# A hybrid mLSTM / Fourier / SwiGLU layer: the Fourier branch folded by symmetry and kept on chip, and the barriers around it removed

**Profiler page.** How to read it: one execution, slowest core, us unless ns; L and a number is a source line. 1 busy time by engine, 2 the same in 40 slices (tenths; PEclk the granted TensorE clock), 3 DMA queues, 4 the chain that set the end, 5 groups by cost and what they waited for, 6 DMA issues and landing times.

```text
span 5509.0 us, 85137 instructions; the slowest of 8 cores (5449.7 to 5509.0 us)
## 1 busy us (share of the span) xinstructions
PE 4865.8 (88%) x25573; PEld 2411.6 (44%) x25573; DVE 2270.6 (41%) x4292; ACT 1298.9 (24%) x2097; POOL 494.9 (9%) x589
## 2 busy tenths in 40 slices
PE   6888999999998988199778199999999999899998
PEld 1353454644644647044333044444444444344443
DVE  1553223233232110055578255555555555122444
ACT  1443233242332110000366222222222222000000
POOL 1201011011110101100231000000000000000000
PEclk8999999999999999599899599999999999999997
DMA  9447447175463323966565533333333342545662
GB/s 249 162 74 81 54 69 96 28 105 70 61 83 65 98 61 112 185 139 134 181 203 166 138 61 65 65 65 66 65 65 65 65 87 55 220 143 180 226 195 86
DMA packets 557976, 604.36 MB, mean 110 GB/s; under 512 B 104928, under 2 KB 486752, under 8 KB 541136
## 3 DMA queue, kind: packets, MB, share of 16 engines
q0 software_dynamic: 260112, 215.06, 26.2%
q1 hardware_dynamic: 282000, 332.21, 20.3%
q10 hardware_dynamic: 15408, 51.65, 2.6%
HBM read 618.24 MB, written 161.01 MB: 141 GB/s over the span
## 4 chain that ended last, share of the span: by engine, by line
PE 75%; DMA 10%; DVE 7%; issue 2%; ACT 2%; POOL 1%; another core or an unknown queue 1%; SPq 1%; DVEq 0%; ACTq 0%; POOLq 0%
PE ps L1628 28%; PE ps L1691 14%; PE ps L643 9%; PE ps L849 6%; DMA wad<-w_ada 3%; PE ps L1049 2%; PE ps L861 2%; DVE stats L1440 2%; PE ps L1223 2%; PE ps L1226 2%; PE ps L1336 2%; PE ps L1340 1%; PE ps L407 1%; DMA sga<-sg_d 1%
## 5 line engine op out<-in xcount | busy, mean ns | idle before, releaser
L1628 PE MATMUL ps<-h2T,wu 128*128 128x512 bf16 x7040 | 1522.4, 379 | 0.0
L1628 PEld LDWEIGHTS ps<-h2T,wu 128*128 128x128 bf16 x7040 | 689.6, 98 | 832.5 <-issue 3.6
L1691 PE MATMUL ps<-wd,zb 128*128 128x512 bf16 x3520 | 786.4, 388 | 32.9 <-DMA zb<-z_d 32.9
L643 PE MATMUL ps<-hT,wbuf 128*128 128x512 bf16 x2560 | 600.7, 390 | 0.0
L1576 ACT ACTIVATE cbuf<-ps,cvT 128x512 f32<-128x512 f32 x440 | 341.6, 776 | 1074.5 <-PE ps L1628 1074.5
L1691 PEld LDWEIGHTS ps<-wd,zb 128*128 128x128 bf16 x3520 | 350.6, 100 | 468.6 <-issue 116.7
L1582 DVE SCALAR_TENSOR_TENSOR cbuf<-ps,cvT,cbuf 128x511 f32<-128x511 f32 x352 | 263.6, 749 | 461.4 <-ACT cbuf L1576 461.4
L849 PE MATMUL ps<-hT,wbuf 128*128 128x512 bf16 x1600 | 354.7, 382 | 33.3 <-DMA wbuf<-w_in 21.4
L643 PEld LDWEIGHTS ps<-hT,wbuf 128*128 128x128 bf16 x2560 | 249.6, 100 | 285.5 <-issue 30.8
L1387 PE MATMUL ps<-wout,mxt 128*128 128x512 bf16 x1280 | 299.0, 397 | 27.9 <-issue 26.7
L1585 DVE SCALAR_TENSOR_TENSOR cbuf<-ps,cvT,cbuf 128x511 f32<-128x511 f32 x352 | 263.9, 750 | 37.4 <-DVE cbuf L1582 0.9
(11 more groups left out here) (207 smaller groups left out, 4731.1 us busy)
## 6 DMA issues: line engine op xcount, KB each, us to landing
zb<-z_d SPq DMA_DIRECT2D x80, 704.0 KB
wu<-w_up POOLq DMA_DIRECT2D x44, 1024.0 KB, 43.9
wch<-w_ada SPq DMA_DIRECT2D x16, 2048.0 KB
wbuf<-w_in POOLq DMA_DIRECT2D x128, 256.0 KB, 6.6
wad<-w_ada POOLq DMA_DIRECT2D x128, 256.0 KB, 4.5
z_d<-zs SPq DMA_DIRECT2D x44, 640.0 KB
wdb_d<-w_down POOLq DMA_DIRECT2D x44, 512.0 KB, 11.4
sg_d<-sgs SPq DMA_DIRECT2D x160, 128.0 KB
```

The costliest lines, as they stand in the source:

```text
L643: S.op(PE, lambda e, k=k: e.matmul(PS[b][:, :], lhsT=wb[:, k, jj * 128:(jj + 1) * 128], rhs=hT[:, k, tb * 512:(tb + 1) * 512], start=(k == ...
L1628: S.op(PE, lambda e, k=k, b=b, tb=tb, wq=wq, jj=jj: e.matmul(PS[b][:, :], lhsT=wus[wq][:, k, jj * 128:(jj + 1) * 128], rhs=h2T[tb][:, k, : ...
L1691: S.op(PE, lambda e, jl=jl, jg=jg, bk=bk, qq=qq: e.matmul(PS[bk][:, :], lhsT=zb_[u % 2][jp][:, jl, ti * 128:(ti + 1) * 128], rhs=wd[jp][:, ...
```

**Old kernel.**

| what | value |
|---|---|
| times of 3 runs | 5490.24, 5668.59, 5811.6 us |
| profiled execution | 5510.52 us, span of its slowest core 5509.0 us |
| spans of the 8 cores | 5449.7 to 5509.0 us, granted clock 0.940 to 0.948 |
| busy: TensorE, VectorE, ScalarE, GpSimd | 88%, 41%, 24%, 9% of the span |
| chain that ended last | TensorE 75%, DMA 10%, VectorE 7% |
| HBM | read 618.24 MB, written 161.01 MB |

**Computes.**

```python
h = _layernorm(x) * (1.0 + sc1) + sh1              # sh1, sc1, g1, sh2, sc2, g2 = silu(cond) @ w_ada + b_ada
p = h @ w_in                                       # q, k, v, o, gates, fr, ga, gb
hm = sigmoid(o) * headnorm(mlstm_bidir(q, k, v, gates))          # 4 heads of 256
fr = fr.reshape(B, T, 4, 256)
fr = jnp.fft.fft2(fr, axes=(1, 3), norm="ortho").real.reshape(B, T, 1024)
mixed = sigmoid(ga) * (hm @ w_br_m) + sigmoid(gb) * (fr @ w_br_f)
x = _layernorm(ALPHA * x + g1 * (mixed @ w_out), ln1_g, ln1_b)
h = _layernorm(x) * (1.0 + sc2) + sh2
u = depthwise_conv3(h @ w_up)                      # 2 * 5632 channels
y = (silu(gate) * val) @ w_down                    # val, gate = split(u)
x = _layernorm(ALPHA * x + g2 * y, ln2_g, ln2_b)
```

**Patch.** The cosine is even and the sine odd in both indices, so the transform is folded. Token t and token T − t of the projected fr are added and subtracted as they leave PSUM (reads with a negative step), channel columns 0 to 128 only are computed for the cosine and 0 to 127 for the sine, and the token transform runs on half of the tokens for half of the outputs; the other half of the outputs is the mirrored combination, written straight into the on-chip tile frT. The leftover rows (token 1024 or 128, channel 128) are computed by small matmuls, and one row per group is put in place by a small DMA. The rows of w_br_f are permuted on the host to the order of channels that results. The projections of fr take the last head's output tiles as hooks. The barriers before and after the Fourier branch are gone: tiles that reuse space carry marks of their former readers and writers. hm is loaded into the space of hT when that is free. w_out is loaded one block of 128 rows at a time, one in each of the 16 column blocks of the merge. The w_ada rows are spread over the fillers and the dense projections of the heads 1 to 3 instead of the fillers alone. At the start, the loads are issued in another order, and the first three input weights (12 pieces) are issued one piece per w_ada chunk.

```diff
     jstate = [0]
...
-    for i in range(3):
-        ln_load(i)
+    ln_load(0)
+    load_ch(0)
+    S.op(SP, lambda e: e.dma_start(out=ptab[:], in_=ptab_d), mwrites=[t_ptab], dma=True)
+    S.op(SP, lambda e: e.dma_start(out=psel[:], in_=psel_d), mwrites=[t_ptab], dma=True)
+    for q in range(2):
+        S.op(SP, lambda e, q=q: e.dma_start(out=pec[q * 64:(q + 1) * 64, :], in_=posemb[0:64, 1024:2048]),
+             mwrites=[t_pec], dma=True)
+    ln_load(1)
+    load_ch(1)
...
-    need_w(0)
-    pump(12)
+    need_w(0, False)
     for kk in range(16):
         ada_chunk(kk)
+        if kk >= 2:
+            pump()
         if kk + 3 < 16:
...
+    def ada_tick():
+        if ada_n[0] < 0:
+            return
+        ada_slot[0] += 1
+        while ada_n[0] < min(128, ada_slot[0] * 128 // 250):
+            ada_row()
+
...
-                    while ada_n[0] < (fcount[0] - 10) * 128 // 150:
-                        ada_row()
+                    ada_tick()
...
+    def x_group(g, j, tb, wb, twb):
+        b = next_bank(0, 4)
+        for k in range(KC):
+            S.op(PE, lambda e, k=k: e.matmul(
+                PS[b][:, :], lhsT=wb[:, k, j * 128:(j + 1) * 128], rhs=hT[:, k, tb * 512:(tb + 1) * 512],
+                start=(k == 0), stop=(k == KC - 1)), reads=[twb[k // 4], t_hm[tb][k]], writes=[tPS[b]])
+        sg_, tsg = stg[j], t_stg[j]
+        if tb in (0, 1, 4):
+            q = tb % 4
...
+        else:
+            lo, hi = (1, 513) if tb == 3 else (513, 1024)
+            src = PS[b][:, ::-1] if tb == 3 else PS[b][:, 511:0:-1]
+            rd = [tsg[0], tsg[1]] if tb == 3 else [tsg[1]]
+            for op_, off in ((ALU.add, 0), (ALU.subtract, OS)):
+                S.op(DVE, lambda e, op_=op_, off=off: e.tensor_tensor(
+                    out=XX[:, j, off + lo:off + hi], in0=sg_[:, lo:hi], in1=src, op=op_), reads=rd,
+                    writes=[tPS[b], t_XX[j]])
...
+    def ch_block(g, blk):
+        b = 7
+        e0 = blk * 128 if blk < 8 else EP + (blk - 8) * 129
+        o0 = OS + blk * 128
+        for j in range(2):
+            S.op(PE, lambda e, j=j: e.matmul(PS[b][:, 0:129], lhsT=XX[:, j, e0:e0 + 128], rhs=dftc[:, j, 0:129],
+                                             start=(j == 0), stop=(j == 1)), reads=[t_XX[j], t_dc], writes=[tPS[b]])
+        for j in range(2):
+            S.op(PE, lambda e, j=j: e.matmul(PS[b][:, 129:257], lhsT=XX[:, j, o0:o0 + 128], rhs=dftc[:, j, 129:257],
+                                             start=(j == 0), stop=(j == 1)), reads=[t_XX[j], t_dc], writes=[tPS[b]])
+        evac(AB[:, g, blk, :], PS[b][:, 0:257], tPS[b], t_AB[g])
+
...
+    chq = []
+    for g in range(4):
+        wf, twf = need_w(NH * 7 + g)
+        for j in range(2):
+            for n_, tb in enumerate((0, 1, 3, 2, 4)):
+                if n_ == 2:
+                    while chq:
+                        chq.pop(0)()
+                x_group(g, j, tb, wf, twf)
+                hook()
+                for _ in range(4):
+                    if chq:
+                        chq.pop(0)()
+        chq = [lambda g=g, blk=blk: ch_block(g, blk) for blk in range(10)] + [lambda g=g: ch_edge(g)]
     while pending:
         p_ = pending.pop(0)
         if p_ is not None:
             p_()
-    if upto <= 3:
-        S.emit()
-        return nc
-
-    S.barrier()
-    A.recs.clear()
+    for c_ in chq:
+        c_()
...
+    frT = A.alloc([128, 8, TOK], BF16, "frT", t_fr)
+    hmT = A.alloc([128, 8, TOK], BF16, "hmT", t_hmk)
+    for k8 in range(8):
+        S.op(SP, lambda e, k8=k8: e.dma_start(out=hmT[:, k8, :], in_=hmT_d[k8]), reads=[t_hmT_d], writes=[t_hmk[k8]],
+             dma=True)
+    A.reset(hs_mark)
+    t_st = Tk()
+    st = A.alloc([128, 8, 1024], BF16, "st", [t_st])
+    S.op(ACT, lambda e: e.dma_start(out=st[:], in_=st2048[0:1024, 0:1024].rearrange("(b p) t -> p b t", p=128)),
+         writes=[t_st], dma=True)
     A.reset(ln_mark)
-    frT_d = dscr("frT_d", [8, 128, TOK], BF16)
-    t_frT_d = Tk()
...
+    def fr_sample(g, z):
+        bE, bO = pair_bank()
+        for blk in range(8):
+            S.op(PE, lambda e, blk=blk: e.matmul(
+                PS[bE][:, :], lhsT=AB[:, g, blk, 0:128], rhs=ct[:, blk, z * 512:(z + 1) * 512], start=(blk == 0),
+                stop=False), reads=[t_AB[g], t_ct], writes=[tPS[bE]])
+        S.op(PE, lambda e: e.matmul(PS[bE][:, :], lhsT=edg[0:1, g, 0, 0:128], rhs=cte[0:1, z * 512:(z + 1) * 512],
+                                    start=False, stop=True), reads=[t_edg[g], t_dc], writes=[tPS[bE]])
+        for blk in range(8):
+            S.op(PE, lambda e, blk=blk: e.matmul(
+                PS[bO][:, :], lhsT=AB[:, g, blk, 129:257], rhs=st[:, blk, z * 512:(z + 1) * 512], start=(blk == 0),
+                stop=(blk == 7)), reads=[t_AB[g], t_st], writes=[tPS[bO]])
+        q = bE // 2 % 2
+        S.op(ACT, lambda e: e.copy(out=tO[q][:], in_=PS[bO][:, :]), writes=[tPS[bO], t_tO[q]])
+        for hi in range(2):
+            S.op(DVE, lambda e, hi=hi: e.tensor_tensor(
+                out=frT[:, 2 * g + hi, z * 512:(z + 1) * 512], in0=PS[bE][:, :], in1=tO[q][:],
+                op=ALU.subtract if hi else ALU.add), reads=[t_tO[q]], writes=[tPS[bE], t_fr[2 * g + hi]])
+        r0, r1, rs = (1537, 2048, slice(511, 0, -1)) if z == 0 else (1025, 1537, slice(None, None, -1))
+        for hi in range(2):
+            S.op(DVE, lambda e, hi=hi: e.tensor_tensor(
+                out=frT[:, 2 * g + hi, r0:r1], in0=PS[bE][:, rs], in1=tO[q][:, rs],
+                op=ALU.add if hi else ALU.subtract), reads=[t_tO[q]], writes=[tPS[bE], t_fr[2 * g + hi]])
+
...
+            fr_sample(g, z)
+        fr_prompt(g)
+        S.op(SP, lambda e, g=g: e.dma_start(out=frT[0:1, 2 * g + 1, :], in_=e128[g:g + 1, :]),
+             reads=[t_e128], writes=[t_fr[2 * g + 1]], dma=True)
     if "fr" in debug:
         dbg["fr"] = dout("dbg_fr", [8, 128, TOK], BF16)
...
-    S.barrier()
-    A.recs.clear()
-    A.reset(ln_mark)
-    hmT = A.alloc([128, 8, TOK], BF16, "hmT")
-    frT = A.alloc([128, 8, TOK], BF16, "frT")
-    t_hf = Tk()
...
-    t_wout, t_bc = Tk(), Tk()
-    for c8 in range(8):
-        S.op(POOL, lambda e, c8=c8: e.dma_start(
-            out=wout[:, :, c8 * 256:(c8 + 1) * 256],
-            in_=w_out[:, c8 * 256:(c8 + 1) * 256].rearrange("(k p) n -> p k n", p=128)), writes=[t_wout], dma=True)
+    A.reset(ln_mark)
+    wout = A.alloc([128, KC, D], BF16, "wout", t_wout)
+    g1bc = A.alloc([128, 2, D], F32, "g1bc", [t_bc])
+    l1g = A.alloc([128, D], F32, "l1g", [t_bc])
+    l1b = A.alloc([128, D], F32, "l1b", [t_bc])
+
+    def load_wout(k):
+        S.op(POOL, lambda e: e.dma_start(out=wout[:, k, :], in_=w_out[k * 128:(k + 1) * 128, :]), writes=[t_wout[k]],
+             dma=True)
...
+            load_wout(cbk)
...
                 PS[bm][:, :], lhsT=wm[:, k, 0:128], rhs=hmT[:, k, tb * 512:(tb + 1) * 512],
-                start=(k == 0), stop=(k == 7)), reads=[twm, t_hf], writes=[tPS[bm]])
...
+                start=(k == 0), stop=(k == 7)), reads=[twf2, t_fr[k]], writes=[tPS[bf]])
         S.op(DVE, lambda e, bm=bm, r2=r2, r3=r3: e.tensor_tensor(out=tm1[r2][:], in0=PS[bm][:, :], in1=sga[r3][:],
...
+    shared["w_br_f"] = np.ascontiguousarray(shared["w_br_f"][perm])
```

More of the change, by code:

```diff
@@ L315, in build_program @@
     NWB = 3
-    wbufs = [A.alloc([128, KC, 256], BF16, "wbuf") for _ in range(NWB)]
     t_wb = [[Tk() for _q in range(4)] for _ in range(NWB)]
+    wbufs = [A.alloc([128, KC, 256], BF16, "wbuf", t_wb[q]) for q in range(NWB)]
     wctr = [0]
@@ L345, in next_bank @@
         return b
-    hT = A.alloc([128, KC, TOK], BF16, "hT")
     t_hT = [Tk() for _ in range(NT)]
+    t_hm = [[Tk() for _ in range(KC)] for _ in range(5)]
+    hT = A.alloc([128, KC, TOK], BF16, "hT", t_hT + [t for q in t_hm for t in q])
     ln_mark = A.mark()
@@ L499, in load_x @@
                  reads=[tpt], writes=[txt])
-    t_hm = [[Tk() for _ in range(KC)] for _ in range(5)]
     def ln_load(i):
         q = i % 3
-        S.op(ACT, lambda e: e.dma_start(out=xt3[q][:], in_=x_rows(i)), reads=([t_gate] if i >= 4 else []),
+        S.op(ACT if i >= 3 else SP, lambda e: e.dma_start(out=xt3[q][:], in_=x_rows(i)),
+             reads=([t_gate] if i >= 4 else []),
              writes=[t_xa[q], t_xb[q]], dma=True)
@@ L561, in build_program, with need_w @@
             jobs += [h * 256, 1024 + h * 256, 2048 + h * 256] + f
+    jobs += [4112 + g * 256 for g in range(4)]
     jstate = [0]
     wbase = wctr[0]
-    def need_w(n):
+    def need_w(n, now=True):
         while jstate[0] < len(jobs) and jstate[0] <= n + NWB - 1:
@@ L742, in build_program @@
     dnr = [A.alloc([128, 2], F32, "dnr", [t_dnr[d]]) for d in range(2)]
+    keep_mark = A.mark()
+    wo_b = A.alloc([128, KC, 256], BF16, "wo", [t_wo])
+    hmTh = [A.alloc([128, 2, 256], BF16, "hmTh", [t_hmTh[q]]) for q in range(2)]
+    whn = A.alloc([128, 256], F32, "whn", [t_whn])
```

(84 more changed lines are left out.)

150 lines of the change are left out of this document (100 added, 50 removed).

**Forecast.** TensorE was taken to bound most of the kernel, but not the rewritten stretch. From 5510.5 us, a gain of 395 there and 30 from w_ada waits, less perhaps 10, gave 5095 us, range 5010 to 5200.

**Effect.** Change in run time: -5.9%.

The kernel became faster: 5132.06 to 5167.54 us in four runs, median 5161.12. The ratio to the kernel before is 0.9407 with a 95% interval of 0.934 to 0.9475. (In some runs of the kernel before, one die ran at a lower granted clock; the ratio leaves those out, and the undisturbed ones of its four are 5470.1 and 5490.24 us.) The profiled pair is 5509.0 us before and 5165.7 us after, a gain of 343.3 us.

The account below looks back on a forecast made before the run.

Parts of the forecast that it names:

- From the last w_ada matmul to the merge, 280 us instead of 675, a gain of 395.: Stretch from 1662 us to about 2337 us, all on the path to the end: 675 us becomes 280, gaining 395.
- 142 us of projection, 40 us of output tiles, 45 us of channel blocks.: Before the merge: projection and output-tile matmuls stay, filling each other's waits; 44 channel blocks at 1 us alternate with evictions.
- 38 us of token transform with 15 us of loads left over.: Folded token transform: about 170 matmuls at 0.222 us, 38 us, mirrored sums on VectorE beside it; 15 us for remaining loads.
- hm alone, at half the bytes, leaves little of the wait.: 134 us wait before the merge: only hm, half the bytes, is still loaded, beside other work; 15 us allowed for the rest.
- Streaming w_out and the rows inside the merge, with the new load order at the start, takes back perhaps 10 us.: Merge and start: streaming w_out and the g1 and ln1 rows, and perhaps the new load order, lose perhaps 10 us.
- The new load order at the start costs something.: Kernel start: the new load order may take some gain back, within the same 10 us as streaming in the merge.
- Spreading the w_ada rows returns 30 us.: w_ada matmuls: spreading their rows may return half of their 57 us of waits, 30 us.
- The strongest way to end slower, mirrored reads many times slower than straight ones.: Fourier branch: some 80 negative-step sums at 7 us add 500 us, giving 5590 us; slower by over 2% had chance 0.02.

**Why the prediction was right in direction and short of its gain.**

The forecast was 5095 us, 415 us below the profiled 5510.5 us; the profiled pair lies 343 us apart.

The main cause of the gain is the folded Fourier branch. From the last filler matmul to the first merge matmul the kernel went from 644–653 us to 295–297 us on every core, 352 us on the profiled pair, of a total gain of 343 us. With the overlap of the last head's tiles undone and the barriers back the stretch was 313 to 316 us, and with the round trip through HBM and one barrier back it was 325 to 338 us. These account for 17 to 21 and 28 to 43 us. On the profiled pair the 352 us are 244 us of the branch with the tail before it (541 us up to 2203 us, now 297) and 108 us of wait from there to the first merge matmul at 2310.8 us. The fold itself is read from the traces and not from a run without it: beside the projections and output tiles, the transforms took 339 us before (481 of passes less 142 of projections) and take 104 us now (225 and 61 us less 142 and 40), 235 us less, with one eighth of the columns in the token matmuls. The 65 to 80 us of the old wait that are not the round trip go with w_out, which with the merge's weights took 67% of the DMA engines' time there, and with an order: the sixteen loads of hm and fr shared one mark, and their queue sat 95.7 us waiting for one to land before it issued the next. How much each of the two is worth stays open.

The main cause of what is missing is the merge. It went from 293–307 us to 344–362 us, because the w_out loads, which used to run while TensorE stood still in front of the merge, now run beside gate loads of which one waits for the other. With a mark of its own for the second gate tile (and the second step's gates loaded ahead of the rows of g1 and ln1), and every load still in the merge, it took 276 to 283 us and the kernel 5055 us instead of 5161 (some 80 of these 106 us are the merge; 20 lie in the heads, within the spread of their cores).

Point by point:

- *From the last w_ada matmul to the merge, 280 us instead of 675, a gain of 395.* Near in the 280 us, wrong in the 675. The new stretch took 319 us (1599.1 to 1918.2), of which 22 us are fillers that now run behind the last w_ada matmul (the last filler starts at 1621.2); from there it is 297 us. But the old stretch, set to end at 2337 us, ran 26 us into the merge, which began at 2310.8 us: the 20 us of work named in its wait are the merge's first 80 matmuls, and they stay. The forecast had them vanish with the wait.
- *142 us of projection, 40 us of output tiles, 45 us of channel blocks.* Right in the sum: 225 us against 227 named, and the output tiles do fill waits. Within it the projections took 152 us, and the last 11 us of channel blocks ran behind it.
- *38 us of token transform with 15 us of loads left over.* Nearly: 61 us, with 48 us of TensorE work.
- *hm alone, at half the bytes, leaves little of the wait.* Right, but not for the reason given. The 119 us in which TensorE stood idle were not a matter of the 10.5 MB of hm and fr alone: loading both again behind a barrier, without w_out beside them and with a mark for each load, cost 43.8 us of TensorE. The rest was w_out, eight loads with 91 us of waits from one to the next, and the chain of hm and fr loads. The time of w_out was counted as gained, though its bytes only moved.
- *Streaming w_out and the rows inside the merge, with the new load order at the start, takes back perhaps 10 us.* This is the step that failed. On the profiled core the merge grew by 64 us from its first to its last matmul (298.2 to 362.4). Counted as the forecast did, from 2337 us, it is 90 us (272 to 362), of which 26 are the first matmuls named above. Most of the 64 is w_out beside the gate loads. With w_out loaded in one bunch at the merge's end, a step took 3.7 us ahead of the bunch, as in the kernel before, and 8.7 us beside it. The rows add little: with them behind the merge it was some 15 us shorter and the gap behind it some 11 us longer, and the kernel before had lost 9.6 us to them too. The trace of the kernel before already held the sign: the gate loads were in its chain that ended last, and their queue waited 2.7 us a step for a first gate tile to land, which with two issues of 0.32 us is 3.3 us against 3.45 us of matmuls. Beside w_out the wait was 3.5 us, a step of the queue 4.2 us. The estimate from these, 80 steps times 0.7 us or 56 us, is near the 64 measured.
- *The new load order at the start costs something.* Wrong in sign: the first projection starts 31 us earlier on the profiled core, and with the old order put back it started 28 to 31 us later again, core by core. How much of it reaches the end could not be told from the spread of the heads, 1387 to 1470 us from core to core and run to run.
- *Spreading the w_ada rows returns 30 us.* Not seen: their DMA waits fell from 57.1 to 9.3 us, but the heads took 9 us less, within their spread.
- *The strongest way to end slower, mirrored reads many times slower than straight ones.* Refuted: 693 ns against 690 ns for 511 or 512 columns of fp32 from PSUM.

The sum, forecast against measured on the profiled pair:

| term | forecast | measured |
|---|---|---|
| up to the last w_ada matmul (start, w_ada waits) | +30 | +63 |
| from there to the merge (before: 2337 us) | +395 | +356 |
| merge, with the start's loads in the forecast | −10 | −90 |
| behind the merge | 0 | +15 |
| whole | +415 | +343 |

The merge alone is off by 80 us, more than the 72 us by which the whole fell short: 54 us are the merge's growth beyond the 10 us allowed, and 26 us are the matmuls counted out of it. The others nearly cancel, which is luck: the first row holds a start that was forecast as a cost, and 22 us of fillers that only moved to the second.

The rate of the DMA engines was never the limit in the merge: 141 GB/s at a share of 0.69 with the chained gate loads, 182 GB/s at 0.87 without the chain. The Trainium skill, page "DMA: Bandwidth & Descriptors", section "Queues, rings and completion order", says that each DMA engine takes turns between the queues that have work for it and drains a whole packet before it switches. The traces agree as far as they go: a gate tile beside w_out lands later, 3.5 us instead of 2.7 us on the mean, while total bandwidth is left over. That it is the packets that hold it up no run here shows.

**What to carry to other kernels.**

When a wait is removed, list what else was being done in it: bytes that were loaded while the engine stood still do not vanish, they move under the next stage and compete with its loads there. A loop that waits for one small load before it issues the next runs at the landing time of a load and not at bandwidth; compare that time with the time of one step of the loop (here, with the two issues, 3.3 and 4.2 us against 3.45 us) before any stream is put beside it. Two tiles that share one mark in a scheduler are loaded one after the other even where nothing needs that order. And before a wait is put into a sum, look where it ends: work that belongs to the next stage may stand at the end of its window.

**What the runs showed of the hardware that was not expected.**

- VectorE reads PSUM backwards at the price of reading it forwards: 693 ns for 511 or 512 columns with a negative step, 690 ns without.
- Taking away the order between two 128 KB loads of a step, and loading the second step's ahead of four 1 MB loads, raised the DMA rate of the merge from 141 to 182 GB/s with the same bytes.
- Gaps of 6.6 and 16.7 us in TensorE's work were followed by matmuls at up to 3.57 us for 8 instead of 1.89 us, the lower of the clock's two levels (1.2 instead of 2.4 GHz); the granted clock of the merge was 0.92 with such gaps and 0.99 nearly without.
- The same code of the heads took from 1387 to 1470 us over cores and runs, and differed between the cores of one run by up to 72 us, so a gain of 10 us ahead of them cannot be read at the end.
